# Scaling the transposed tiles of slabs 1 to 3 on ScalarE, eight instructions a tile, instead of one on VectorE

**Trace summary.** One profiled execution on the slowest core, in us unless ns is written; L12 is line 12 of the kernel. 1 busy time (PEld: TensorE's weight loads), 2 busy tenths in 40 slices (PEclk: granted clock), 3 DMA queues, 4 the chain that ended last, 5 costly groups with the idle time before them and its releaser, 6 DMA issues.

```text
span 465.7 us, 7214 instructions; the slowest of 8 cores (460.9 to 465.7 us)
## 1 busy us (share of the span) xinstructions
PE 395.4 (85%) x2296; PEld 191.8 (41%) x2296; DVE 276.4 (59%) x395; ACT 168.2 (36%) x268; POOL 132.6 (28%) x186
## 2 busy tenths in 40 slices
PE   0047759787999999995999999996999998899994
PEld 0035335343444444541444445442444444344441
DVE  2145987868676563699576744698354436632245
ACT  3164434440456423512365424321341414322222
POOL 6110432340235513201224522112325160122212
PEclk9999988998999999999999999999999999999998
DMA  8999789999105000313204000317000000360004
GB/s 162 236 196 255 110 124 215 171 166 181 49 2 182 0 1 0 121 63 129 98 0 182 0 1 1 137 77 238 2 1 1 2 2 0 135 227 0 1 0 180
DMA packets 18259, 42.50 MB, mean 91 GB/s; under 512 B 1328, under 2 KB 5936, under 8 KB 18224
## 3 DMA queue, kind: packets, MB, share of 16 engines
q0 software_dynamic: 9008, 13.24, 19.0%
q1 hardware_dynamic: 9216, 28.82, 17.9%
HBM read 46.90 MB, written 8.39 MB: 119 GB/s over the span
## 4 chain that ended last, share of the span: by engine, by line
PE 66%; DVE 17%; issue 7%; DMA 4%; ACT 2%; POOL 2%; DVEq 1%; POOLq 0%; ACTq 0%; SPq 0%
PE ps L547 35%; PE ps L680 8%; PE ps L648 6%; PE ps L659 6%; PE ps L559 5%; DMA sb_xa<-x_c 3%; PE ps L608 3%; DVE sb_qkf L833 2%; DVE sb_t L831 2%; DVE sb_t L829 2%; DVE sb_kZ L847 2%; PE ps L624 1%; PE ps L572 1%; ACT sb_xs L717 1%; DVE sb_sz L918 1%
## 5 line engine op out<-in xcount | busy, mean ns | idle before, releaser
L547 PE MATMUL ps<-sb_hT,sb_w_in 128*128 128x512 bf16 (+1 forms) x968 | 216.9, 375 | 10.6 <-DVE sb_qkf L833 9.6
L547 PEld LDWEIGHTS ps<-sb_hT,sb_w_in 128*128 128x128 bf16 x968 | 91.4, 98 | 116.8 <-issue 17.7
L510 POOL TENSOR_TENSOR sb_mT<-sb_sg 128x512 bf16<-128x512 f32 x32 | 42.5, 1329 | 149.0 <-DVE sb_sg L932 149.0
L680 PE MATMUL ps<-sb_w_out,sb_mT 128*128 128x512 bf16 x256 | 58.7, 379 | 1.5 <-DVE sb_xa L948 1.5
L928 DVE SCALAR_TENSOR_TENSOR sb_sg<-sb_sg,ps 128x512 f32<-128x512 f32 x32 | 21.9, 684 | 49.5 <-PE ps L648 49.5
L559 PE MATMUL ps<-sb_w_in,sb_hT 128*128 128x128 bf16 (+1 forms) x264 | 41.0, 302 | 7.0 <-DVE sb_qkf L833 3.7
L762 ACT ACTIVATE sb_sg<-ps 128x512 f32<-128x512 f32 x32 | 19.1, 596 | 76.7 <-POOL sb_mT L510 65.3
L902 DVE TENSOR_TENSOR sb_PT<-sb_PT,sb_msk 128x1024 bf16<-128x1024 bf16 x32 | 26.8, 837 | 32.7 <-ACT sb_PT L748 32.7
L748 ACT ACTIVATE sb_PT<-ps 128x1024 bf16<-128x1024 f32 x32 | 32.7, 1020 | 16.9 <-PE ps L608 16.7
L572 PE MATMUL ps<-sb_idb,sb_xs 128*128 128x128 bf16 x136 | 12.4, 245 | 30.0 <-ACT sb_xs L717 28.7
L810 DVE TENSOR_TENSOR sb_hT<-ps,sb_cst 128x1024 bf16<-128x1024 bf16 x17 | 20.6, 1220 | 28.6 <-PE ps L572 28.6
(11 more groups left out here) (87 smaller groups left out, 444.5 us busy)
## 6 DMA issues: line engine op xcount, KB each, us to landing
sb_xa<-x_c SPq DMA_DIRECT2D x20, 512.0 KB, 7.0
sb_ro<-x_c SPq DMA_DIRECT2D x12, 512.0 KB, 6.3
sb_w_in<-w_in_l POOLq DMA_DIRECT2D x2, 2048.0 KB, 41.5
out_c<-sb_ro SPq DMA_DIRECT2D x8, 512.0 KB, 2.7
out_c<-sb_xa SPq DMA_DIRECT2D x7, 512.0 KB, 2.9
sb_w_in<-w_in_l POOLq DMA_DIRECT2D x3, 1024.0 KB, 45.3
sb_w_out<-w_out_l POOLq DMA_DIRECT2D x1, 2048.0 KB, 57.6
sb_w_out<-w_puT_l POOLq DMA_DIRECT2D x1, 1024.0 KB, 25.1
```

The source lines that it names most:

```text
L510: e.tensor_tensor(out=mT[:, st[2], :], in0=sg0[:, :], in1=sg1[:, :], op=ALU.add).then_inc(sem("pool_m"), 1)
L547: mm = e.matmul(bank(bankof[st], n), lhsT=w_in[:, kc, c0:c0 + 128], rhs=hT[s % 2][:, kc, 0:n], start=(kc == 0), stop=(kc == 7))
L680: mm = e.matmul(bank(y + h), lhsT=mT[:, kc, t * 128:(t + 1) * 128], rhs=w_out[:, kc, h * 512:(h + 1) * 512], start=(kc == 0), stop=(kc == 7))
```

**Timings so far.**

- time, median of 3 runs: 468.66 us (467.84 to 469.25)
- profiled execution, its own time: 467.54 us
- its span on the slowest core (core 7): 465.7 us; all cores 460.9 to 465.7
- granted TensorE clock, by core: 0.973 to 0.989
- busy: PE (TensorE matmul): 395.4 us, 85%
- busy: DVE (VectorE): 276.4 us, 59%
- busy: ACT (ScalarE): 168.2 us, 36%
- busy: POOL (GpSimd): 132.6 us, 28%
- chain that ended last, by engine: PE 66%, DVE 17%, issue 7%, DMA 4%, ACT 2%
- DVE, ACT and PE busy from 62 to 92 us (slab 1's tiles): 23.99, 12.75 and 22.30 of 30 us
- DVE, ACT and PE busy from 284 to 322 us (slab 3's tiles and queries): 30.72, 12.18 and 33.21 of 38 us

**Task.**

```python
def rms_norm(x, gain):
    xf = x.astype(jnp.float32)
    y = xf * lax.rsqrt(jnp.mean(xf * xf, axis=-1, keepdims=True) + RMS_EPS)
    return (y * gain.astype(jnp.float32)).astype(x.dtype)

def reference(x, norm_gain, w_in, ...):
    h = rms_norm(x, norm_gain[l])
    proj = h @ w_in[l]          # (tokens, 1024) @ (1024, 4352)
    pool_u, pool_z, q, k, v, attn_z, gate_logits = jnp.split(proj, SPLIT_POINTS, axis=-1)
    ...                         # pooling branch and attention branch, both gated by SiLU
    merged = gates[:, :, 0] * pool_branch + gates[:, :, 1] * attn_branch
    x = x + merged @ w_out[l]
    return rms_norm(x, final_gain)
```

**Change tried.** Steps TR of slabs 1 to 3 are renamed TA in the plan, at the same places. ScalarE carries out the scaling of a TA step in eight instructions, each on one block of 128 columns with the gain of that block as a scale by partition; VectorE keeps the tiles of the halo and of slab 0. The waits for the free `hT` buffer go along, and TensorE waits for the eighth instruction of a tile where it waited for the one. Otherwise all is unchanged: the work of TensorE, the order of the steps, buffers and transfers.

```diff
     def norm_tile(s, t):
-        chunk("TR", s, t)
+        chunk("TR" if s <= 0 else "TA", s, t)
...
-        FREES = {"TR": "dve_hT", "V": "act_v", ...
+        FREES = {"TR": "dve_hT", "TA": "act_hT", "V": "act_v", ...
...
                 def bank_free(st):
                     for h in held[st]:
-                        if fresh(seen, FREES[h[0]], nth[h]):
-                            e.wait_ge(sem(FREES[h[0]]), nth[h])
+                        v = 8 * nth[h] if h[0] == "TA" else nth[h]
+                        if fresh(seen, FREES[h[0]], v):
+                            e.wait_ge(sem(FREES[h[0]]), v)
+
+                def hT_there(s, t):
+
+                    name, v = ("dve_hT", nth[("TR", s, t)]) if s <= 0 else ("act_hT", 8 * nth[("TA", s, t)])
+                    if fresh(seen, name, v):
+                        e.wait_ge(sem(name), v)
...
@block.scalar
+                    elif k == "TA":
+                        t = st[2]
+                        e.wait_ge(sem("pe_hT"), NT + 1 + nth[st])
+                        if s >= 2 and t == 0:
+                            e.wait_ge(sem("pe_g1"), nth[("G1", s - 2, 7)])
+                        if s == 1 and t == 0:
+                            e.wait_ge(sem("pe_hp"), 4)
+                        for kc in range(8):
+                            e.activation(out=hT[s % 2][:, kc, t * 128:(t + 1) * 128],
+                                         in_=bank_bf(bankof[st])[:, kc * 128:(kc + 1) * 128], func=AF.Copy,
+                                         scale=cst[:, CS_GAIN + kc:CS_GAIN + kc + 1]).then_inc(sem("act_hT"), 1)
...
@block.vector
                     if k == "TR":
                         t = st[2]
                         e.wait_ge(sem("pe_hT"), nth[st])
-                        if s >= 2 and t == 0:
-                            e.wait_ge(sem("pe_g1"), nth[("G1", s - 2, 7)])
-                        if s == 1 and t == 0:
-                            e.wait_ge(sem("pe_hp"), 4)
                         e.tensor_tensor(out=hT[s % 2][:, :, t * 128:(t + 1) * 128],
                                         in0=bank_bf(bankof[st]).rearrange("p (k t) -> p k t", k=8), in1=gain_b,
                                         op=ALU.mult).then_inc(sem("dve_hT"), 1)
```

More of the change, by code:

```diff
@@ L348, in pair @@
             return ps[:, i * 512:(i + 2) * 512]
-        FREES = {"TR": "dve_hT", "V": "act_v", "QK": "dve_cos", "HP": "dve_hist", "PU": "act_pu",
+        FREES = {"TR": "dve_hT", "TA": "act_hT", "V": "act_v", "QK": "dve_cos", "HP": "dve_hist", "PU": "act_pu",
                  "PZ": "dve_spz", "FA": "act_fold", "FB": "dve_fold", "Z": "dve_sz", "S": "act_exp", "PV": "dve_go", "FT": "act_goT",
@@ L536, in fm_chunk @@
                     last = 3 if s != HALO else 0
-                    if fresh(seen, "dve_hT", nth[("TR", s, last)]):
-                        e.wait_ge(sem("dve_hT"), nth[("TR", s, last)])
+                    hT_there(s, last)
                     if wname is None:
@@ L552, in tm_chunk @@
                     s, t = st[1], st[2]
-                    if fresh(seen, "dve_hT", nth[("TR", s, t)]):
-                        e.wait_ge(sem("dve_hT"), nth[("TR", s, t)])
+                    hT_there(s, t)
                     if fresh(seen, "w_" + wname, 16):
@@ L565, in _ @@
                     k, s = st[0], (st[1] if len(st) > 1 else None)
-                    if k == "TR":
+                    if k in ("TR", "TA"):
                         i = tile_no(s, st[2]) % 2
```

**Forecast.** The prediction took ScalarE's order to set the pace in slabs 2 and 3 (+6 us) and VectorE's queue in slab 1 (-3 us), summing to +3 us: 471.7 us, range 466.5 to 477.5 us.

**After the run.** The edit cost 1.7% of the run time.

The change made the kernel slower: 476.72 us (median of 4 runs, 476.39 to 478.29) against 468.96 us before (median of 4, 467.84 to 470.49), a ratio of 1.017 with a 95% interval of 1.0132 to 1.0207, or +7.8 us. The forecast was 471.7 us, +3 us, with a range of 466.5 to 477.5 us.

The account below looks back on a forecast made before the run.

Parts of the forecast that it names:

- this mechanism: Slabs 2 and 3: scalings of tiles 0 and 1 precede tile 3's square on ScalarE, delaying copy, transpose and key projection 2.9 us.
- 1.45 us for a tile: ScalarE's eight scalings of one tile, overlapping back to back: 8 x 0.17 + 0.1 = 1.45 us.
- upper bound: ScalarE's eight scalings of a tile at 0.276 us each: 2.2 us a tile, 4.4 us later for two tiles.
- +3 us for each of slabs 2 and 3: Last tile's copy, transpose and key projection come 2 x 1.45 = 2.9 us later in each slab; twice, +6 us.
- -3 us for slab 1: Beside slab 0's attention, VectorE is the queue and ScalarE nearly free; moving the scalings there gains 3 us.
- about 2.5: Slab 1: ScalarE would scale the tile about 2.5 us sooner; the first V projection had waited 3.32 us for VectorE.
- up to 1.45 us for later exponentials: Slab 1: the exponentials of the attention running beside it start up to 1.45 us later.
- +6 - 3 = +3 us: Whole kernel: +6 us from slabs 2 and 3, -3 us from slab 1, giving 471.7 us; slower had chance 0.60.
- VectorE's relief: Slabs 2 and 3: VectorE was not what copy, transpose and key projection waited for; its rope work starts from the later projection.

**Why the prediction had the direction right and the size too small.**

**The main cause.** In slabs 2 and 3 the scalings of tiles 0 and 1, 2.17 us each, stand in ScalarE's queue ahead of the square and the scaled copy of tiles 2 and 3, which TensorE is waiting for. The prediction named this mechanism, and it holds: counted from the slab's first transpose, the last transpose of slab 3 moved from 8.23 to 12.37 us. With VectorE scaling all tiles as before and ScalarE given eight idle copies at those places, the transpose moved to 12.40 us and the kernel took 480.19 us. Those copies were longer (2.45 us a tile), and TensorE's clock fell further on some cores; but the three cores with the highest clock ended late too, at 470.7 to 471.2 us against 460.9 to 465.7 before. So it is mostly ScalarE's time that costs, and only in part that the scaled tiles come later. With the same instructions behind the squares, the transpose came at 10.37 us and the kernel took 473.61 instead of 476.72 us.

**The step that failed: 1.45 us for a tile.** The prediction took eight instructions at 0.17 us, from a copy of a V projection out of PSUM that overlapped the instruction behind it, and gave 2.2 us as an upper bound, for instructions that do not overlap. Measured were 2.16 to 2.19 us in slabs 2 and 3, 0.27 us an instruction: the bound was met, but by instructions that do overlap and are slower. The copy of the V projection has a constant scale; the scaling reads its scale by partition from memory. With the constant 1.0 in its place, everything else unchanged, a tile took 1.43 to 1.47 us and the kernel 471.28 us, 5.4 us less. A scale by partition thus cost 0.085 us an instruction (26.3 / 96 - 18.1 / 96). The trace before had shown this: ScalarE's copy of 1024 columns with a scale by partition took 1141 ns, its square of the same columns with a constant 1049 ns. The Trainium skill, "ScalarE: Activation LUTs", section "What ACT_TABLE_LOAD costs", has about 93 ns for each pointer operand, which is an operand read by partition; these runs agree (85 ns at 128 columns, 92 ns at 1024).

**+3 us for each of slabs 2 and 3.** The prediction took twice the price of a tile, 2.9 us, as the slip of the last transpose and of all behind it. Slab 3 of the change shows four parts instead. With tiles of 2.17 us, two make 4.3 us. Of this 0.5 us was free, because GpSimd had been late for tile 2's sum of squares by 0.66 us before and by 0.16 after; the copy of tile 3 came 3.67 us later, and so did the last transpose (3.68 us) on the cores whose clock stayed at 1.00. The third part was left out: tile 3's own scaling, which the key projection needs, stood behind other work of ScalarE. It started 3.0 us after the transpose (core 4, at a clock of 1.00) and took 2.2 us, so that the key projection came 5.34 us behind that transpose in place of 4.35: 1.0 us more, 4.67 in all. The fourth was left out too: TensorE's clock. On core 7 it was granted 0.86 from the first to the last transpose and 0.94 behind the key projection, where it had been 1.00 before, so part of the work ran at 1.2 instead of 2.4 GHz, and eight output matmuls took 3.33 us instead of 1.89. Compared with the cores at 1.00, this cost 0.46 us at the last transpose, which vanished in the wait for the scaled tile 3, and 0.54 us at the end of the stretch: 5.22 us on core 7, 4.68 us at the steady clock. Slab 2 lost 4.38 us on core 7. That includes a gain of 1.2 us that this slab also shows, at a clock of 1.00, when only slab 1's tiles are moved.

**-3 us for slab 1.** Too much. With slab 1's tiles alone on ScalarE the kernel took 467.62 us against 469.01, a ratio of 0.9971 (0.9943 to 0.9999). The first V projection's wait fell from 3.32 to 1.34 us, by 2.0 us where the prediction had about 2.5. The prediction also allowed up to 1.45 us for later exponentials of the attention, which are ScalarE's work too, and took off too little for them: the second V projection, which had not waited, then waited 2.26 us for ScalarE, and VectorE stood idle 3.48 us for the exponentials instead of 1.96. Taking work off the crowded engine moved the queue to the next one.

**The sum.** Forecast: +6 - 3 = +3 us. Measured: -1.4 us for slab 1 and, by difference, about +9.2 us for slabs 2 and 3, together +7.8 us. Two terms were off in the same direction. That the kernel with constant scales, at the price that the prediction gave a tile, took 471.28 us, close to the 471.7 us forecast, is partly chance: its slip in slab 3, 2.2 us, is below the 2.9 us of the sum, and slab 1 gave back less than 3.

**VectorE's relief.** No gain from it shows in slabs 2 and 3, as predicted: its busy time there fell by 4.7 and 4.5 us, and the stretches grew by 4.4 and 5.2 us. At the steady clock, slab 3's slip of 4.67 us at the key projection was still 4.68 us at the end of the stretch.

**What to carry to other kernels.**

An engine that is 36% busy can still set the pace: before work is moved to it, read in its order which instructions stand behind the new ones and who waits for them, and put the new work where the engine is waiting for another. Price a small instruction from a row with the same kinds of operands, a scale by partition included, and count it eight times if it comes eight times. A queue that is relieved gives back only as much as the next queue allows.

**What the runs showed that was not expected.**

- Back to back, ScalarE's copies of 128 columns from PSUM took 0.27 us each with a scale by partition and 0.18 to 0.19 us with a constant, while a single record is 412 and 362 ns long: in such a row the record's mean is not the cost, the busy time divided by the count is.
- With nearly the same waits of TensorE in slab 2 (1.85 and 2.85 us on core 1, 1.83 and 2.83 us on core 0), the granted clock behind the idle copies was 0.78 on one core and 1.00 on the other. From slab 2's first transpose to the end, core 1 took 5.0 us longer; the other 4.6 us of its lag were there before. What decides the clock between two cores with equal waits stays open.
- A lower clock need not cost what its slower matmuls suggest: in slab 3 of the change, 1.4 us of longer output matmuls on core 7 delayed the key projection by nothing, since TensorE waited there for ScalarE at either clock (17.23 us after the first transpose on core 7, 17.25 on core 4).
- With slab 1 alone moved, the kernel gained 1.4 us, and slab 2's stretch alone was 1.2 us shorter (38.73 against 39.95 us at a clock of 1.00), all of it behind the key projection. Why VectorE's rope work there (the rotation of keys and queries) is shorter stays open.
